# The low halves of the ten gate weight units move from VectorE to GpSimd

## What was changed

GpSimd subtracts the high halves for the ten gate units, in one run of ten instructions that stands ahead of its later constants. Each waits until the ring slot is free and the high half is there, and raises a semaphore of its own. VectorE passes these ten units over. The waits of TensorE for a low half, and of SyncE for a stage buffer, go to the new semaphore for a gate unit and to the old one, with its count less by the gate units before, for any other.

```diff
@@ load_unit
-                sp.eng.wait_ge(*sp.at("lo_ready", Affine(u - NSTAGE + 1, per)))
+                sp.eng.wait_ge(*lo_at(sp, u - NSTAGE, per))
@@
+        def lo_at(ln, u, per):
+
+            if ln.i is None and u in GATE_UNITS:
+                return sem("lo_ready_pool"), GATE_UNITS.index(u) + 1
+            return ln.at("lo_ready", Affine(u + 1 - sum(g < u for g in GATE_UNITS), per))
+
+        def split_lo_pool(g):
+
+            for u in GATE_UNITS:
+                g.wait_ge(sem(USED), u - NRING + 1)
+                g.wait_ge(sem("hi_ready"), u + 1)
+                g.tensor_tensor(wlo[u % NRING][:], stage[u % NSTAGE][:], whi[u % NRING][:].bitcast(F32),
+                                ALU.subtract).then_inc(sem("lo_ready_pool"), 1)
+
@@ split_lo
+                if dve.i is None and u in GATE_UNITS:
+                    dve.unit += 1
+                    continue
@@ unit_begin
-            pe.eng.wait_ge(*pe.at("lo_ready", Affine(u + 1, per)))
+            pe.eng.wait_ge(*lo_at(pe, u, per))
@@ block.gpsimd
+            split_lo_pool(g)
             g.wait_ge(*tile_at("n1b", "x", 0))
             g.memset(ada_m[:], 0.0).then_inc(*pool.mark("bias_zero"))
```

## The program it belongs to

```python
def rglru_coeffs(u, w_a, b_a, w_i, b_i, lam):
    # r, i: sigmoid of a block-diagonal product of u with w_a, w_i
    # a = exp of -8 * softplus(-lam) * r ; b = sqrt(1 - a*a) * i * u
    ...
def rglru_mixer(h_x, h_c, w_in, conv_w, conv_b, w_a, b_a, w_i, b_i, lam, w_out, need_ctx):
    # gelu branch and recurrent branch of h @ w_in; u = centred_dwconv(recurrent branch)
    # for each direction: scan of the context, then of x; y = (sum of directions) * gelu, @ w_out
    ...
```

## Where the time went without the edit

| what | before |
|---|---|
| time, median of 3 (lowest to highest) | 1824.98 us (1823.82 to 1829.63) |
| the profiled execution: its own time, its span | 1828.18 us, 1826.5 us |
| PE busy | 1629.5 us (89%) |
| DVE busy | 1129.8 us (62%), 1828 instructions |
| ACT busy | 871.6 us (48%) |
| POOL busy | 11.6 us (1%), 36 instructions |
| L374, low halves on DVE | 428 instructions, 514.8 us, mean 1223 ns |
| stretch 783 to 815 us of the recurrence (32 us): busy | DVE 30.40, PE 28.82, ACT 25.55, POOL 0.00 us |

### Its profile

How to read it: one execution, slowest core, us unless ns; L and a number is a source line. 1 busy time by engine, 2 the same in 40 slices (tenths; PEclk the granted TensorE clock), 3 DMA queues, 4 the chain that set the end, 5 groups by cost and what they waited for, 6 DMA issues and landing times.

```text
span 1826.5 us, 24315 instructions
## 1 busy us (share of the span) xinstructions
PE 1629.5 (89%) x8786; PEld 1325.1 (73%) x8786; DVE 1129.8 (62%) x1828; ACT 871.6 (48%) x1399; POOL 11.6 (1%) x36
## 2 busy tenths in 40 slices
PE   3989989899999998987769999788878899999989
PEld 1764448788888896865659999675656887878768
DVE  2445563744444466699845666686554677777876
ACT  3235445722232245776544444635332556656564
POOL 1000000000000000000000000000000000000000
PEclk8999999999999999999857999899888799999999
DMA  8277642423333322333044666442210478878785
GB/s 329 75 280 259 247 184 70 127 76 97 92 101 99 98 70 67 95 111 97 24 116 125 186 185 189 122 138 93 81 58 1 139 251 299 277 262 286 261 291 170
DMA packets 193625, 279.71 MB, mean 153 GB/s; under 512 B 12306, under 2 KB 111092, under 8 KB 187388
## 3 DMA queue, kind: packets, MB, share of 16 engines
q1 hardware_dynamic: 191888, 269.92, 45.9%
q0 software_dynamic: 1152, 8.39, 1.1%
q10 hardware_dynamic: 492, 0.18, 0.0%
HBM read 277.40 MB, written 1.05 MB: 152 GB/s over the span
## 4 chain that ended last, share of the span: by engine, by line
PE 61%; DVE 18%; DMA 9%; ACT 8%; issue 3%; ACTq 0%; SPq 0%; DVEq 0%; POOL 0%; POOLq 0%
PE bank L401 52%; DMA stage<-in_w_dram 7%; DVE weights_lo L374 5%; ACT weights_hi L362 3%; PE bank L638 2%; PE bank L1211 1%; PE bank L1195 1%; DVE work L2517 1%; DMA work<-in_c_ctx_dram 1%; PE bank L1179 1%; DVE work L2554 1%; ACT act_hi L469 1%; DVE turn L2545 1%; DVE work L2564 1%; DVE work L2396 1%
## 5 line engine op out<-in xcount | busy, mean ns | idle before, releaser
L374 DVE TENSOR_TENSOR weights_lo<-stage,weights_hi 128x1024 fp32r<-128x1024 f32 x428 | 514.8, 1223 | 140.0 <-ACT weights_hi L362 127.1
L362 ACT ACTIVATE weights_hi<-stage 128x1024 fp32r<-128x1024 f32 x428 | 442.4, 1057 | 263.7 <-DMA stage<-in_w_dram 115.5
L401 PE MATMUL bank<-act_hi,weights_hi 128*128 128x256 f32 (+2 forms) x1072 | 346.2, 323 | 30.5 <-DVE act_lo L483 19.8
L401 PE MATMUL bank<-act_lo,weights_hi 128*128 128x256 f32 (+2 forms) x1072 | 343.6, 321 | 0.0
L401 PE MATMUL bank<-act_hi,weights_lo 128*128 128x256 f32 (+2 forms) x1072 | 343.5, 320 | 0.0
L401 PEld LDWEIGHTS bank<-act_hi,weights_hi 128*128 128x128 f32 x1072 | 216.2, 202 | 48.3 <-issue 21.9
L401 PE MATMUL bank<-weights_hi,ff_hi 128*128 128x512 f32 x560 | 221.5, 396 | 8.3 <-DVE weights_lo L374 6.2
L401 PE MATMUL bank<-weights_hi,act_hi 128*128 128x512 f32 (+1 forms) x488 | 200.0, 410 | 29.2 <-DVE act_lo L2578 16.9
L401 PEld LDWEIGHTS bank<-act_lo,weights_hi 128*128 128x128 f32 x1072 | 216.3, 202 | 10.9
L401 PEld LDWEIGHTS bank<-act_hi,weights_lo 128*128 128x128 f32 x1072 | 216.1, 202 | 10.9
L401 PE MATMUL bank<-weights_hi,ff_lo 128*128 128x512 f32 x560 | 219.5, 392 | 0.0
(11 more groups left out here) (378 smaller groups left out, 1857.1 us busy)
## 6 DMA issues: line engine op xcount, KB each, us to landing
stage<-in_w_dram SPq DMA_DIRECT2D x192, 512.0 KB, 4.6
stage<-in_mlp_w_dram SPq DMA_DIRECT2D x128, 512.0 KB, 4.0
ada_rows_in<-in_ada_w_dram SPq DMA_DIRECT2D x40, 1024.0 KB, 5.5
stage<-in_w_in_dram SPq DMA_DIRECT2D x32, 512.0 KB, 4.3
stage<-in_lru_w_in_dram SPq DMA_DIRECT2D x20, 512.0 KB, 4.6
ada_rows_in<-in_ada_w_dram POOLq DMA_DIRECT2D x8, 1024.0 KB, 13.4
stage<-in_attn_w_qkv_dram SPq DMA_DIRECT2D x12, 512.0 KB, 5.2
stage<-in_lru_w_out_dram SPq DMA_DIRECT2D x10, 512.0 KB, 4.7
```

The lines of the kernel that those rows point to most:

```text
L362: act.eng.activation(whi[u % NRING][:], stage[u % NSTAGE][:], ACT.Copy).then_inc(sem("hi_ready"), 1)
L374: dve.eng.tensor_tensor(wlo[u % NRING][:], stage[u % NSTAGE][:], whi[u % NRING][:].bitcast(F32), ALU.subtract).then_inc(sem("lo_ready"), 1)
L401: m = pe.eng.matmul(ps, l, r, start=start and j == 0, stop=stop and j == 2, skip_group_check=True)
```

## Timing with the edit

The edit cost 0.83% of the run time.

| what | before | after |
|---|---|---|
| time, median of 4 (lowest to highest) | 1825.45 us (1823.82 to 1829.63) | 1841.54 us (1837.77 to 1844.43) |
| ratio, with its 95% interval | | 1.0083 [1.0063, 1.0103] |
| span of the profiled execution | 1826.5 us | 1836.0 us |
| L374 before, L391 after: low halves on DVE | 428 | 418 |
| POOL busy | 11.6 us | 39.5 us |

The kernel became slower by 16.1 us (1841.54 less 1825.45). The last row is read from the timelines of DVE. In the profiled executions the recurrence alone grew by 15.17 us. The one after is the fastest of its four; it came into the recurrence 3.09 us earlier and took 2.6 us less behind it, so its span differs by 9.5 us only.

What follows compares the result with a forecast made beforehand. VectorE was taken to set the recurrence's pace; +2.3 us in three blocks, +4.6 in block 3 and 2 to 3 at the first pair gave +14, taken as +12 us for partly free overlap: 1837 us, range 1817 to 1843.

Steps and rivals of the forecast that it cites:

- the gain of the removal: VectorE's chain in blocks 0, 1 and 2: a pair of gate low halves leaves, 2.27 us each, so 6.8 us.
- four of the ten halves: The other four gate halves, where VectorE has slack or TensorE is fed already: counted as no gain.
- a pair of GpSimd subtractions: If VectorE stands still while GpSimd runs, a pair costs 4.6 us where 2.27 was saved: +2.3 us in three blocks.
- 4.6 us at the scans: GpSimd starts near 833 us, in the middle of VectorE's scans in what it calls block 3: +4.6 us.
- 2 to 3 us at the first pair: Cost of GpSimd's first pair of subtractions, ahead of the low halves TensorE waits for: some 2 to 3 us.
- a GpSimd select: Second affine_select overlapping VectorE's scale: 0.95 instead of 0.62 us, scale 1.06 instead of 0.75; taken as mutual slowing.
- one GpSimd subtraction: Scaled from a 128x512 select of 0.62 us by four times the elements read: at most 2.5 us, taken as 2.3.
- the sum: Standstill in three blocks, at block 3 and at the first pair: +14 us, taken as +12 with overlap partly free.
- The rival case: Two-input VectorE operations aren't held up, GpSimd hides all ten halves: 1818.2 us; chance of faster by over 0.3% 0.21.

## Review

### Why the prediction was right, and where its sum was off

The main cause: while GpSimd ran one of its subtractions of two tiles in SBUF, VectorE's next operation with two tiles in SBUF stood still. A product of 0.69 us took 2.89 us, 2.20 us more for each GpSimd instruction, and a pair of scans took 2.78 and 2.66 us instead of 0.69 and 0.75. These operations are the path in this part of the kernel, so the kernel went from 1825.45 to 1841.54 us, ratio 1.0083 [1.0063, 1.0103]. The recurrence, from its first tap to the first scan of its last block, grew by 15.2 us: 12.8 us are the standstill less the time saved, and 2.6 us are matmuls of TensorE at half the clock. With only a private subtraction of GpSimd added to the kernel before, read by nobody, the time rose from 1826.79 to 1841.76 us; with memsets in their place it was 1826.56 us. Beside private subtractions three taps of the convolution, which read one operand from PSUM, took 2.31 us, as alone. The Trainium skill (SBUF — State Buffer, "Who interferes with whom") says that a VectorE instruction with two SBUF inputs contends with a GpSimd instruction that reads SBUF and not with one that only writes it. The traces agree on both halves: 0.69 us became 2.89 us beside the subtractions and stayed 0.69 us beside the memsets.

Point by point:

- The prediction put the gain of the removal at 6.8 us, three pairs of low halves of 2.27 us that stood in VectorE's chain. It held: with the ten low halves left out and nobody making them, the recurrence was 6.73 us shorter in the same measure and the kernel took 1820.53 instead of 1826.79 us. That four of the ten halves were worth nothing held with it.
- It put a pair of GpSimd subtractions at 4.6 us of standstill, 2.3 us net of the saving, in three places. Measured: two holds of 2.20 us, net 2.14 us in each of the three blocks.
- It put 4.6 us at the scans (those of block 2, which it calls block 3), where nothing is saved, and 2 to 3 us at the first pair, ahead of the low halves that TensorE waits for. Measured: 4.00 and 2.37 us.
- It drew the standstill from a GpSimd select of 0.95 instead of 0.62 us and a VectorE scale of 1.06 instead of 0.75 us. That pair shows a slowing by 0.3 us, not a standstill over the whole instruction, and the scale has one tensor input; holds of 2.20 us came to light only in the changed kernel.
- It took one GpSimd subtraction at 2.3 us. Measured: 2.81 us on average, of which 2.20 us held a product; the rest lay beside the VectorE operation already under way. The Trainium skill (GPSIMD Engine Reference, "3.1 Elementwise — side-by-side cycle accounting") has 4497 ns for an add of two fp32 inputs at 2048 elements, so an estimated 2.25 us at 1024. That lies near the 2.20 us for which VectorE was held.
- What was off is the sum. It has no term for TensorE: in two blocks the last six gate matmuls took 2.94 instead of 1.65 us, at a granted clock of 0.50 instead of 1.00, 2.6 us in all. TensorE had waited longer for the taps in both blocks; what brought the clock down stays open, as it fell also beside the memsets, with no product stretched and no longer wait.
- From a standstill of 14 us, net of the saving, the sum took 2 us away, a guess, for overlap that might be partly free. Measured, this net standstill came to 12.8 us (2.4 + 6.4 + 4.0), as the holds were a little shorter than 2.3 us: 2.20 us at the products, 2.09 and 1.91 us at the scans. With 2.6 us for TensorE, less 0.2 us elsewhere, the recurrence grew by 15.2 us where 12 was forecast, and the kernel took 1841.54 us where 1837 was. The interval of the ratio allows a growth of 11.5 to 18.8 us, so it is the trace and not the kernel's time that tells 15 from 12.
- The rival case, that GpSimd would hide all ten halves at 1818.2 us, is what the kernel with nobody making the halves nearly shows (1820.53 us). It failed because VectorE was held.

Another story was open: that GpSimd is slow, and that its halves reach TensorE late or free the stage buffers late. The private subtractions, which nobody waits for, slow the kernel without any late half. In the changed kernel no wait of TensorE in the recurrence ended with a half of GpSimd, and ScalarE waited 7.6 us there for loads of weights, before 8.3 us. In block 0 GpSimd was also done with both halves at 763.79 us (758.27 plus 5.52); before, VectorE was done with its pair at 765.57 us (763.22 plus 2.35).

### What to carry to other kernels

Work moved to GpSimd is off the path only if VectorE's operations at that time don't need what GpSimd's do. Look in the timeline at what VectorE runs in those microseconds: products, scans and casts between SBUF tiles stood still here, taps that read PSUM did not. A busy share of 1% for GpSimd says nothing on what its next instruction costs others.

### What the runs showed of the hardware beyond what was expected

- A cast with a single SBUF input was held as well: 1.20 instead of 0.30 us beside a GpSimd subtraction.
- The hold isn't the length of the GpSimd instruction: instructions of 128x1024, 2.81 us on average, held a product 2.20 us, and those of 128x512, 1.44 us on average, held 0.72 to 0.84 us each. Two small ones cost VectorE 1.6 to 1.7 us, one large one 2.2 us; the small ones worked in place on a single tile, so size alone isn't shown to be the reason.
- Six matmuls of TensorE took 2.94 us at a granted clock of 0.50 and 1.65 us at 1.00, with the same work. The lower clock came behind waits of 2.94 and 7.28 us for VectorE in the changed kernel, and behind waits of 0.74 and 1.75 us beside the memsets, where the kernel before kept 1.00 with the same waits.
